# A change of the order of work on four queues of an encoder layer: output gates, early copies, twin sums, branch loads, and a filler tile

**Trace summary.** One profiled execution on the slowest core, in us unless ns is written; L12 is line 12 of the kernel. 1 busy time (PEld: TensorE's weight loads), 2 busy tenths in 40 slices (PEclk: granted clock), 3 DMA queues, 4 the chain that ended last, 5 costly groups with the idle time before them and its releaser, 6 DMA issues. The chain is left out here.

```text
span 1064.0 us, 12973 instructions
## 1 busy us (share of the span) xinstructions
PE 1022.1 (96%) x4642; PEld 837.8 (79%) x4642; DVE 738.0 (69%) x845; ACT 442.0 (42%) x630; POOL 616.9 (58%) x374
## 2 busy tenths in 40 slices
PE   8999999999999999999979999999999999899996
PEld 6888788888877888887867888878888778688885
DVE  4867777304778774657896878868788586848755
ACT  3133333212343344583746584665846741002022
POOL 3662524455343333534379999999999735365323
PEclk9999999999999999999989999999999999999999
DMA  8353231476232121315334434344343685937012
GB/s 319 108 169 119 99 119 63 155 256 198 99 118 97 61 79 50 130 69 190 117 109 138 148 100 139 100 139 140 100 145 91 236 303 211 378 107 297 1 53 107
DMA packets 63541, 150.50 MB, mean 141 GB/s; under 512 B 6784, under 2 KB 7168, under 8 KB 63360
## 3 DMA queue, kind: packets, MB, share of 16 engines
q1 hardware_dynamic: 54848, 127.69, 35.8%
q10 hardware_dynamic: 8640, 22.11, 5.3%
HBM read 108.88 MB, written 40.89 MB: 141 GB/s over the span
## 5 line engine op out<-in xcount | busy, mean ns | idle before, releaser
L681 POOL TENSOR_SCALAR w_hi<-raw 128x1024 fp32r<-128x1024 f32 (+1 forms) x46 | 60.1, 1307 | 283.4 <-PE proj L817 225.1
L817 PE MATMUL proj<-xt_hi,w_hi 128*128 128x512 f32 x480 | 194.9, 406 | 3.6 <-DVE stage_out L1511 1.2
L819 PE MATMUL proj<-xt_hi,w_lo 128*128 128x512 f32 x480 | 188.4, 393 | 0.0
L818 PE MATMUL proj<-xt_lo,w_hi 128*128 128x512 f32 x480 | 188.4, 393 | 0.0
L716 POOL TENSOR_TENSOR w_lo<-raw,w_hi 128x512 fp32r<-128x512 f32 x66 | 130.1, 1974 | 11.6 <-ACT w_hi L1150 7.2
L684 POOL TENSOR_TENSOR w_lo<-raw,w_hi 128x1024 fp32r<-128x1024 f32 (+1 forms) x46 | 122.4, 2660 | 3.8
L817 PEld LDWEIGHTS proj<-xt_hi,w_hi 128*128 128x128 f32 x480 | 90.6, 189 | 21.1 <-issue 2.3
L819 PEld LDWEIGHTS proj<-xt_hi,w_lo 128*128 128x128 f32 x480 | 90.5, 189 | 20.1
L818 PEld LDWEIGHTS proj<-xt_lo,w_hi 128*128 128x128 f32 x480 | 90.8, 189 | 14.2
L1192 ACT ACTIVATE probs<-masked,neg_max 128x385 f32<-128x385 f32 (+1 forms) x64 | 38.0, 593 | 140.5 <-DVE neg_max L1586 140.5
L1004 PE MATMUL proj<-xt_hi,w_hi 128*128 128x512 f32 x224 | 88.9, 397 | 6.4 <-POOL w_lo L716 4.7
(11 more groups left out here) (195 smaller groups left out, 2470.8 us busy)
## 6 DMA issues: line engine op xcount, KB each, us to landing
raw<-stream SPq DMA_DIRECT2D x52, 512.0 KB, 4.4
presum_a<-stream SPq DMA_DIRECT2D x42, 256.0 KB, 2.8
sums<-presum_a SPq DMA_DIRECT2D x42, 256.0 KB, 2.0
raw<-sums SPq DMA_DIRECT2D x38, 256.0 KB, 2.6
spill<-part ACTq DMA_DIRECT2D x16, 512.0 KB, 2.8
merges<-stage_out ACTq DMA_DIRECT2D x32, 256.0 KB, 3.0
raw<-stream SPq DMA_DIRECT2D x31, 256.0 KB, 2.6
raw_half<-stream SPq DMA_DIRECT2D x21, 256.0 KB, 2.8
```

The source lines that it names most:

```text
L681: nc.gpsimd.tensor_scalar(hi, raw[:, raw_slot, cols], 1.0, 0.0, ALU.mult, ALU.add)\
L817: begun = nc.tensor.matmul(bank, wh, mov_hi, start=first, stop=False)
L818: nc.tensor.matmul(bank, wh, mov_lo, start=False, stop=False)
L819: return begun, nc.tensor.matmul(bank, wl, mov_hi, start=False, stop=last)
```

**Starting point.**

- median of three runs: 1066.35 us (1065.85 to 1067.94)
- the profiled execution: 1065.85 us, span 1064.0 us
- PE busy: 1022.1 us, 96%
- POOL busy: 616.9 us, 58% (from 560 to 850 us nearly without a break)
- DVE busy: 738.0 us, 69%
- ACT busy: 442.0 us, 42%
- mean granted clock of TensorE: 0.995

**Task.**

```
proj = x @ w_in + b_in                       # q, k, v, g_attn, x_rnn, g_rnn, m_attn, m_rnn
attn = window_attention(rope(q), rope(k), v, sink) * silu(g_attn)
xc   = centred_depthwise_conv(x_rnn, conv_w, conv_b)          # width 4
r, i = sigmoid(xc @ wa + ba), sigmoid(xc @ wx + bx)           # 10 blocks of 128, 2 directions
a    = exp(-8 r softplus(-lam))
h    = a h + sqrt(1 - a^2) * (i xc)           # one scan forward, one backward, summed
rnn  = h * silu(g_rnn)
merged = sigmoid(m_attn) * (attn @ w_branch_attn) + sigmoid(m_rnn) * (rnn @ w_branch_rnn)
x    = layernorm(alpha * x + merged @ w_out + b_out)
```

**Patch.** Six places, none of which adds or removes an operation:

- the `filler` tile has 8 columns in place of 40, so all that is laid out behind it moves down by 128 bytes a partition;
- SP loads branch units 4 and 5 after the parts of column tiles 2 and 3, and the last state ahead of both;
- in blocks 3 to 9 ACT does `merge_gate` 2 and 3 ahead of the sigmoids of the first gate stage;
- in blocks 2 to 8 ACT does `merge_gate` 0 ahead of early copy 2;
- in block 2 DVE does `silu_gate` and the first `one_less_decay` ahead of `t_low(2)` and `t_sums(3)`, and `t_low(3)` behind the second `one_less_decay`;
- in block 9 ACT and DVE split states 4 and 5 after the last state is stored and summed, not before.

```diff
-        allot(ctx, "filler", [P, 40])
+        allot(ctx, "filler", [P, 8])
...
             load_branch(3)
-            load_branch(4)
             load_h(9, 4)
-            load_branch(5)
             load_parts(2)
             load_parts(3)
+            load_branch(4)
+            load_branch(5)
             load_parts(4)
...
                 if b >= PLAIN:
                     early_copy(m - (2 if q is not None else 1), 3)
+                    merge_gate(m - (2 if q is not None else 1), 2)
+                    merge_gate(m - (2 if q is not None else 1), 3)
                 if b < PLAIN:
                     pad_x(b + 1, FILLS["x", b + 1])
                 if b:
                     act.wait_ge(rnn_done, b)
                 sigmoids(b, 0)
-                if b >= PLAIN:
-                    merge_gate(m - (2 if q is not None else 1), 2)
-                    merge_gate(m - (2 if q is not None else 1), 3)
...
                     sigmoid_of(b)
-                    h_high(4)
-                    h_high(5)
                     store_state(b)
-                    for t in range(6, RNN_BLOCKS):
+                    for t in range(4, RNN_BLOCKS):
                         h_high(t)
...
                     high_weights(m, 6)
+                    merge_gate(m, 0)
                     early_copy(m, 2)
-                    merge_gate(m, 0)
                     store_state(b)
...
                 if b == 2:
-                    t_low(2)
-                    t_sums(3)
                     silu_gate(b)
                 one_less_decay(b, 0)
                 if b == 2:
-                    t_low(3)
+                    t_low(2)
+                    t_sums(3)
...
                 one_less_decay(b, 1)
+                if b == 2:
+                    t_low(3)
...
-                if last_one:
-                    h_low(4)
-                    h_low(5)
...
-            for t in range(6, RNN_BLOCKS):
+            for t in range(4, RNN_BLOCKS):
                 h_low(t)
```

**Predicted.** TensorE, busy 96%, was taken to bound, with an equally long DVE and ACT loop. Terms: 9.0 through block 3, 17.7 blocks 4 to 8, 3.4 block 9, 7.3 branch units: 1065.85+37.4 = 1103.3 us; range 1086 to 1119.

**After the run.** New time over old: 1.0366, so slower.

Over four runs each on one chip the changed kernel takes 1105.28 us (1104.39 to 1108.88) and the kernel before 1067.03: a ratio of 1.0366, interval 1.0339 to 1.0392. The forecast was 1103.3, 37 us slower; it is 38. The profiled execution took 1108.32 us, 3.0 above its median, with a span of 1106.5.

A forecast was written before the change was run, and what follows sets the result against it.

The forecast's parts named there:

- the loop of the blocks: Recurrent blocks: delayed gates and sigmoids lengthen the DVE and ACT loop from 44.6 to 48.1 us, +3.5 a block.
- block 2: DVE's reorder and the delayed early copy leave PE idle 8.8 us, then at half clock; block 3 starts 11.1 us later.
- the end: Branch units after the blocks: reordered loads and later state splits make PE wait, mainly ahead of unit 4; +7.3 us.
- Edit F, the filler: Smaller filler tile moves later tiles by 128 bytes, all alike: zero, at most 1 us either way.
- Rival 4: That the filler alone moves the time; no row for it, no own chance, counted in the rest of 0.03.
- U: Time reference in a block: the start of DVE's first sum of a merge product.
- rival 1: Smaller loss, 1091 us: gate stores land in 2.0 us, less POOL beside DVE, unit 4's load hidden; chance 0.25.
- The fourth early copy: ACT's copy in each block waits for PE's product and comes 1.5 us late, adding 1.25 to the loop.
- The two stalls lie in one loop and do not add: PE's block waits, 2.3 at the early copy and 2.0 at the gates, less 0.5 to 0.8 of old waits: 3.5.
- Rival 2: PE's clock falls at every block boundary, 2.5 us each for two stalls, seven times: 1121 us; chance 0.13.
- rival 3: Faster: storing the state 5 us sooner removes PE's waits at 911 and 925, -5, 1061 us; chance 0.03.
- Q: Branch stage: when the first gated part is done, forecast 887.6; PE may start unit 4 at Q+20.0.

The follow-up runs named there:

- A to E: All five order changes, filler left at 40 columns, against the kernel before: 1102.47 us, ratio 1.0334, +35.6.
- A and B: Only output gates 2 and 3 ahead of the sigmoids and gate 0 ahead of early copy 2, against the kernel before: 1093.89 us, ratio 1.0242, +27.0.
- A: Only output gates 2 and 3 (merge_gate) ahead of ACT's sigmoids, against the kernel before: 1100.65 us, ratio 1.0310, +33.5.
- B: Only output gate 0 (merge_gate) ahead of early copy 2 on ACT, against the kernel before: 1087.04 us, ratio 1.0173, +19.8.
- C: Only DVE's order in block 2 (silu_gate and one_less_decay ahead of low parts and sums), against the kernel before: 1069.74 us, ratio 1.0029, +2.5.
- D and E: Only SP's later loads of branch units 4 and 5 and the later split of states 4 and 5, against the kernel before: 1072.89 us, ratio 1.0060.
- D: Only SP's order, branch units 4 and 5 loaded after parts 2 and 3, against the kernel before: 1073.12 us, ratio 1.0056, +5.4.

**Why the forecast held, and where it did not.**

The time is right to 2 us, and for the orders alone (A to E, 1102.47) to 0.8. The largest part, the loop of the blocks, was right in its mechanism and its size. That the whole comes out as close as this is partly luck: block 2 was put too high, the end and the filler too low, and these misses cancel.

**Edit F, the filler, was the step that failed.** "So zero; at most 1 us either way" rested on matmuls of xt and t tiles having one rate at different offsets. That compared only two moving tiles with the same weights, and in kernel.py `t1_hi` begins exactly 65,536 bytes behind `xt_hi`, so their equal rates say nothing of a shift by 128 bytes between weights and moving tiles. It measured +4.8 alone and +2.7 on top of the rest. Rival 4 ("has no row for it") had no chance of its own, and it was the one that came true.

**A and B, the loop.** Forecast +3.5 a block, 48.1; measured 48.0 with A and B, 48.2 after. Sigmoids at U+11.6 (measured 11.4), conv at U+15.5 (15.0), the 3.85 us of the store (gate 1's store issued at 714.05, sum 3 free at 717.74: 3.7, and not the 2.0 of rival 1). The fourth early copy was to wait for PE's product and to begin at U+32.2 (before U+28.4, and 2.25 and 1.5 more); in A to E it waits 1.84 and begins at U+32.1. The first of the two terms is 1.9 there in place of 2.25 (conv at U+15.1), and the second, worked out as 1.5 from 2.5 less 0.77, should have been 1.7. PE's two waits were forecast at 2.3 and 2.0; they are 1.1 to 1.8 and 0.3 to 2.4, and with the old filler 2.1 to 2.2 and 0.2 to 1.1. "The two stalls lie in one loop and do not add" is shown: 27.0 together against 33.5 and 19.8 apart. What the forecast did not see is that each alone is dear, and A dearer than the pair. B, put in front of A's wait, turns one wait of 3.3 to 3.6 us into one of 2.2 and one of 1.1 or less, and what the clock loses behind the first comes out of the second.

**The clock.** "PE's clock 1.00 in blocks 4 to 8" is wrong for the orders: 0.96 in blocks 4 to 7 of A to E, behind a wait of 2.2 us, and 1.00 in block 8. Rival 2's mechanism was there, its price was not, since product 6 has the wait for the sigmoids behind it. With the small filler the wait is mostly 1.2 and the clock stays at 0.98 to 1.00. In A alone no such wait stands behind the fall, and a block takes 49.3 in place of 48.0. The second gate stage begins at the same distance from U in both, and the fourth early copy, which waits for PE, 1.7 later: so the slow matmuls behind the wait lengthen the block, and the longest blocks are those with the lowest clock.

**C and B in block 2.** Block 3 was to start 11.1 later; it starts 8.7 later in A to E, and 13.2 in the kernel after, of which 4.9 were there when block 2 began. PE's wait for its second twin product was rightly foreseen (0.7 and 5.1 more; 5.35 in A to E, 4.61 after), and U was not: +4.1 forecast, 558.56 less 556.84 = +1.7 measured. DVE is 1.3 us late at t3's sums (539.72 against 538.44) and not 2.6. So PE's wait for the copy behind the output gate is 7.3 us in A to E where 8.8 was forecast.

**Blocks 3 to 9.** From there to unit 0 the forecast adds 19.0 (30.1 less 11.1), and A to E 19.8.

**D and E.** Forecast +7.3 in one execution's rows. From unit 0 to the end it is 219.4 (span 1072.7, start 853.30) less 212.1 = 7.3 in D and E alone, 8.5 in A to E. The sum is right and its terms are not: unit 2 waits 3.7 and not 1.9 (the scans take 7.5 beside POOL, 4.46 before), with a clock loss of 1.7 of its own in A to E (7.17 for 24 matmuls of 5.44), and PE stands 4.2 to 5.9 ahead of unit 4 and not 8.5. What unit 2 loses unit 4 does not wait for again. The waits at 911 and 925, of which rival 3 spoke, did go, but these two took their place. Unit 4's weights were there at Q+18.6 (in the kernel after, Q = 922.03, PE 940.67) where Q+20.0 was forecast.

**The sum.** In A to E, block 3's start is 2.4 early, the blocks 0.8 long, the end 1.2 long: 37.4 forecast, 36.9 measured in this execution and 35.6 in the medians. The filler's 2.7 is what brings the whole to 38.3. The parts measured alone nearly add: 27.0 + 2.5 + 6.0 = 35.5 against 35.6. D and E lie in a stage of their own; C shares block 2 with B, so that part of the agreement may be chance.

**What to carry to other kernels.**

Before a delay on one engine is priced, find the loop it lies in and what the next wait of PE will be: a stall ahead of another wait is partly free, and a longer stall with no wait behind it costs its clock as well (A and B together +27.0, A alone +33.5). A change that moves a tile in SBUF is a change in its own right: time it alone, with the count of matmuls begun in a stretch where PE is never idle. And where one queue issues all loads in a fixed order, a load put behind loads that wait for work of another engine waits for that work too, as in D.

**What the runs showed of the hardware.**

**Distance between stationary and moving tile.** With 40 columns of filler a matmul of 512 columns begins every 0.2267 us, with 24 or 8 every 0.2333, at granted clock 1.00 and with no idle time. The weight tiles lie ahead of the filler, the moving ones behind. The gate products, which have weight tiles of their own ahead of the filler, start 0.2333 us apart in the kernel after as well. Why 64 or 128 bytes count was not found, and other distances were not tried. The Trainium skill ("TensorE: Matmul & The Clock Gate", Part 2) says that TensorE reads SBUF through two independent ports, one for the moving operand and one for weights; from that one would expect no effect of the distance, and the runs show one. Part 1 of that page of the Trainium skill puts the start-to-start time of 512 columns at 215.7 ns at full clock; this kernel's is 226.7 at best, and the measurement decides.

**The clock behind short waits.** The granted clock was 0.65 over product 6 at 657.63, behind a wait of 2.19 us, and 1.00 over the same product at 850.95, behind one of 2.18. It was 1.00 behind the waits of 2.79 and 2.32 in the earlier trace rows and behind the 2.94 of C alone (550 to 600). But it was 0.58 from 710.71 to 713.50 in the kernel after, behind a wait of 1.84. So the length of a wait does not tell by itself.

**The scans beside POOL.** The same two scans took 4.46 us at 870.69 before, with POOL idle, and 7.48 at 898.20 after, with POOL at work for 5.2 of them. That POOL is the cause is read from this coincidence alone. If it is, an order that moves the scans against POOL's work changes their price by 3 us, and unit 2 waits for them.
